# Filler products, reordered first tiles and an early scatter index in a one-core hybrid mixer and mixture-of-experts kernel

## The chip, the cores and the metric

The kernel runs on one core of a Trainium2 chip. The metric is the device time of one execution in microseconds (us), as the median of several runs; smaller is better. The engines are named as the profile names them: PE (TensorE products, with PEld for its weight loads), DVE (VectorE), ACT (ScalarE), POOL (GpSimd) and SP, which issues transfers; a q behind a name (PEldq, DVEq) is that engine's instruction sequencer.

## The reference, cut to what matters

One layer over 1,024 latent and 256 context tokens of 1,024 channels, in float32:

```python
sx1, cx1, gx1, sx2, cx2, gx2 = split(silu(c) @ w_mod + b_mod, 6)       # likewise for c_ctx
hx = rmsnorm(x, norm1) * (1 + cx1) + sx1                               # 1024 latent rows
hc = rmsnorm(ctx, norm1) * (1 + cc1) + sc1                             # 256 context rows
u, q, k, v, g, r = split(hx @ w_in)                                    # likewise hc @ w_in
y = concat(pool_mixer(u), gated_linear_attention(q, k, v, g, r)) @ w_out
x = x + gx1 * y
h2 = rmsnorm(x, norm2) * (1 + cx2) + sx2
# 16 experts, two per token; the chosen rows are sorted into blocks of 128
y = (silu(xblk @ w1[e]) * (xblk @ w3[e])) @ w2[e]
x = x + gx2 * scatter_add(weight * y)
out = rmsnorm(x, norm_f)
```

## The kernel before, in words

Every engine's program is written out by hand in its own block, and the engines meet at semaphores. Exact products are made from three float32r products: each operand is split into a high part (an ACT copy) and a low part (a DVE subtraction), and PE multiplies high by high, high by low and low by high.

**The first tiles.** A tile is 128 tokens. For a tile, ACT squares and sums the row (`square`), POOL makes the factor in two small steps (`pow_ready`), the row is scaled (`scale_rows`, DVE), PE transposes it (`turn_half`), and DVE (channels 0 to 511) or ACT (512 to 1023) applies the modulation while it leaves PSUM (`hx_out`); then `half_high` on ACT and `half_low` on DVE split it. The modulation itself comes from four products over slices of `w_mod` (`modulation(0)` to `(3)`, in the order of `MODS`), whose rows ACT copies out (`mod_out`) and PE turns into columns (`turn_mod`); `modulate(0)` on DVE needs the first two, `modulate(1)` the last two. The first two weight parts (value columns, 256 each) are split by `part_high` and `part_low`. The first four tiles (`NH`) are multiplied by channel halves: `half_proj(t)` takes channels 0 to 511 of both parts, `proj(n)` later the other half. SP issues all these loads in one list without waits, so they come in that order. From step 4 of `proj` on, DVE also sums the later modulation slices (`late_sum`), whose loads wait for its progress.

**The experts.** After the mixer and the routing, a loop over 16 pairs of blocks runs on PE, ACT, DVE and POOL; `last` is the number of blocks in it, known only at run time (22 here), and one last block follows the loop. Each engine tests `i + s < last` for both blocks of a pair. In a block PE multiplies by `w1`, `w3` and `w2`; ACT and DVE meanwhile split the next expert's weights (`high`, `low`); DVE weighs the result (`weigh`), and POOL copies the block's row numbers into `block_dst` and starts the scatter-add into `x_dram` (`add_rows`, line 690). `keep_busy(3)` puts three products without use in front of the first block. After the last scatter-add of the loop (`rows_added`), SP loads the eight row tiles back, ACT squares them, DVE normalises and SP stores them.

Of the kernel before, what the change touches and what calls it, by code (L numbers as in the profile page):

```python
# [24 lines left out]
I32 = mybir.dt.int32  # L25
# [5 lines left out]
P = 128  # L31
# [48 lines left out]
def hybrid_block(nc, x, c, ctx_in, c_ctx, w_mod, b_mod, norm1, norm2, w_in, w_gk2, b_gk, w_pool,  # L80
                 pool_scale, gla_gain, w_out, w_router, router_bias, w1, w3, w2, norm_f, inv_counts, out):
    with ExitStack() as stack:
# [116 lines left out]
        with nc.sbuf_tensor("lead_columns", [P, O_G + D], F32), \  # L199
# [65 lines left out]
            late_used macc_ready mrow_done mrow_ready m_chain bmod_loaded mrow_stored bcast_loaded g2_loaded nf_loaded  # L265
            ss_ready pow_ready scaled turned hx_a hx_v hx_high hx_low part_high part_split half_used wp_loaded
# [5 lines left out]
            u_high u_split wo_high wo_split g_high g_split y_done gated x2_ready ss2_ready pow2_ready hx2_ready hx2_turned hx2T_ready logit_done rl_out  # L272
            r_chain route_ready rank_done slots_done tok_table table_ready
# [8 lines left out]
        part_loaded, late_loaded, out_loaded = ([sem(f"{n}{i}") for i in range(2)] for n in ("part_loaded", "late_loaded", "out_loaded"))  # L282
# [24 lines left out]
        FIN_GROUPS = [(0, 1), (1, 1), (2, 2), (4, 2), (6, 2), (8, 1)]  # L307
# [3 lines left out]
        NV = 2 * NT  # L311
        group_no = {g: n for n, g in enumerate(groups)}
# [135 lines left out]
        block_dst = sb("block_dst", [P, 1], I32)  # L448
# [23 lines left out]
        def _(sp):  # L472
# [32 lines left out]
            load_part(0)  # L505
            load_part(1)
# [4 lines left out]
            load_last_mod(1)  # L511
            for t in range(NH, NT):
# [73 lines left out]
        def _(pool):  # L586
# [77 lines left out]
            for t in range(NX + 1):  # L664
# [5 lines left out]
                if t >= 1:  # L670
                    u = t - 1
                    pool.wait_ge(S["ss2_ready"], u + 1)
                    link(pool, bc, pool.tensor_scalar(stat[:, NT + u:NT + u + 1], stat[:, u:u + 1], 1.0 / D, EPS, ALU.mult, ALU.add))
                    pool.tensor_tensor(stat[:, 2 * NT + u:2 * NT + u + 1], stat[:, NT + u:NT + u + 1], expo[:, 0:1], ALU.pow)\
                        .then_inc(S["pow2_ready"], 1)
                    pool.wait_ge(S["pow2_ready"], u + 1)
# [12 lines left out]

            def add_rows(b, s):  # L690

                pool.tensor_copy(block_dst[:, :], slot_tok[:, bass.ds(b, 1)]).then_inc(S["dst_ready"], 1)  # L692
                pool.wait_ge(S["dst_ready"], b + 1)
                pool.sem_inc(S["load_seen"], 1)
                pool.indirect_dma_start(out=x_dram, out_offset=bass.IndirectOffsetOnAxis(ap=block_dst[:, :], axis=0),  # L695
# [12 lines left out]
            gather(2)  # L708
            pool.wait_ge(S["y_ready"], 4)
            add_rows(0, 0)  # L710
            with pool.Fori(0, NB // 2) as pair:
                i = pair * 2
                for s in range(2):
                    with pool.If(i + (s + 1) < last):
# [8 lines left out]
                        add_rows(b, 1 - s)  # L723
            pool.wait_ge(S["y_added"], 16 * last)
# [23 lines left out]
        def _(act):  # L748
# [46 lines left out]
            def part_high(m, i):  # L795
                act.wait_ge(part_loaded[m % 2], 16 * (m // 2 + 1))
# [48 lines left out]

            square(0)
# [15 lines left out]
            square(4)  # L862
            for t in range(NH):
                hx_out(t)
                half_high(t, 1)
# [58 lines left out]
            for t in range(NX + 2):  # L924
# [39 lines left out]
                if 1 <= t <= NX:  # L964
# [5 lines left out]
                    act.activation(hx2[:, w % 2, :], x2_of[w], ACT.Square, accum_out=stat[:, w:w + 1]).then_inc(S["ss2_ready"], 1)  # L970
# [46 lines left out]
            turn_out(0)  # L1017
            with act.Fori(0, NB // 2) as pair:
                i = pair * 2
                for s in range(2):  # L1020
                    with act.If(i + s < last):
                        b = i + s
                        e, word = entry(act, b)
                        with act.If(word > NE - 1):
                            place = [place_of(e, j) for j in range(3)]
                            arrived(0, e)
                            act.wait_ge(S["l1a_half"], b + 1)
                            act.sem_inc(S["load_seen"], 1)
                            high(0, place[0] * UNIT, 0)
                            gate_up(b)  # L1030
                            high(0, place[0] * UNIT, 1)
                            arrived(1, e)
                            act.wait_ge(S["l1b"], b + 1)
                            act.sem_inc(S["load_seen"], 1)
                            high(1, place[1] * UNIT, 0)
                            hidden_high(b, 0)
                            act.wait_ge(S["l1c"], b + 1)
                            act.sem_inc(S["load_seen"], 1)
                            high(1, place[1] * UNIT, 1)
                            turn_out(b + 1)  # L1040
                            hidden_high(b, 1)
                            arrived(2, e)
                            act.wait_ge(S["l2_half"], b + 1)
                            act.sem_inc(S["load_seen"], 1)
                            high(2, place[2] * UNIT, 0)
# [1063 lines left out]
```

## Time and profile before

| | before |
|---|---|
| median of 3 runs | 947.62 us (946.87 to 947.96) |
| the profiled execution | 947.57 us, span 945.8 us |
| PE busy | 881.1 us (93%) |
| DVE, ACT, POOL busy | 634.0 us (67%), 404.0 us (43%), 197.9 us (21%) |
| granted TensorE clock, mean | 0.972 |
| chain that ended last | PE 67%, DVE 13%, DMA 10%, ACT 4%, issue 3% |

The span runs from the first to the last instruction; 1.8 us of the profiled execution lie outside it. The granted clock is 1.00 at 2.4 GHz and 0.50 at 1.2 GHz. The chain is followed back from the last instruction, at each step to what released it; a busy share is an average over stages, and what an edit is worth is read from the stage in which it stands.

### The profile page before, as it was taken

The page shows a single profiled execution, that of the slowest core. Times are in us where ns is not written, and L with a number is a line of the kernel's source. Part 1 is how long each engine was busy: PE and PEld are TensorE (multiplying, and loading weights), DVE is VectorE, ACT ScalarE, POOL GpSimd, SP SyncE. Part 2 cuts the span into 40 slices and gives each one's busy share as a digit, 9 for nine tenths or more (in the row PEclk, how much of TensorE's full clock was granted, in tenths as well). Part 3 has the DMA queues.
Part 4 walks back from the last instruction along what each step waited for, and adds up shares of the span by engine and source line. Part 5 has one row for each costly group of instructions (what it writes and reads, how often), then busy time and mean ns, then how long its engine had stood idle before and what let it go on. Part 6 is the DMA issues. An engine that isn't in the chain of part 4 may idle for free.

```text
span 945.8 us, 15742 instructions
## 1 busy us (share of the span) xinstructions
PE 881.1 (93%) x5719; PEld 748.6 (79%) x5720; DVE 634.0 (67%) x877; ACT 404.0 (43%) x559; POOL 197.9 (21%) x215
## 2 busy tenths in 40 slices
PE   4999999999999899999989999999999999999880
PEld 1788877888897577887889888988888898898760
DVE  1658555689867547555884669499755755799943
ACT  3573365301224422221422456376542543676731
POOL 4232000000000110110011314144422313334233
PEclk9899999999999999999979999999999999999985
DMA  9845446502035033122957869799978769699775
GB/s 339 308 143 170 131 134 182 175 13 68 21 134 179 14 121 112 68 90 90 335 180 263 267 198 337 219 325 379 379 237 297 221 173 316 201 345 364 265 220 213
DMA packets 81253, 194.55 MB, mean 206 GB/s; under 512 B 4042, under 2 KB 12399, under 8 KB 81210
## 3 DMA queue, kind: packets, MB, share of 16 engines
q1 hardware_dynamic: 70624, 158.87, 47.8%
q0 software_dynamic: 7712, 25.10, 10.8%
q10 hardware_dynamic: 2874, 10.01, 2.7%
q8 instruction: 28, 0.46, 0.2%
q14 instruction: 15, 0.12, 0.0%
HBM read 168.53 MB, written 25.71 MB: 205 GB/s over the span
## 4 chain that ended last, share of the span: by engine, by line
PE 67%; DVE 13%; DMA 10%; ACT 4%; issue 3%; POOL 1%; SPq 1%; DVEq 0%; ACTq 0%; POOLq 0%
PE ps L2022 21%; PE ps L2033 7%; PE ps L1735 6%; PE ps L1732 6%; DMA raw<-in_w_dram 5%; PE ps L2038 3%; PE ps L1913 2%; PE ps L2016 2%; DMA arena<-in_x_dram 2%; PE ps L1904 1%; PE ps L1751 1%; PE ps L1906 1%; PE ps L1905 1%; DMA arena<-x_rows 1%; DVE arena L1199 1%
## 5 line engine op out<-in xcount | busy, mean ns | idle before, releaser
L2022 PE MATMUL ps<-w3h,xTh 128*128 128x256 f32 x368 | 105.9, 288 | 0.0
L2022 PE MATMUL ps<-w3h,xTl 128*128 128x256 f32 x368 | 104.1, 283 | 0.0
L2022 PE MATMUL ps<-w3l,xTh 128*128 128x256 f32 x368 | 104.1, 283 | 0.0
L1545 DVE TENSOR_TENSOR w1l<-raw,w1h 128x2048 fp32r<-128x2048 f32 x30 | 68.6, 2287 | 30.5 <-ACT w1h L989 30.5
L989 ACT ACTIVATE w1h<-raw 128x2048 fp32r (+1 forms) x32 | 61.1, 1912 | 60.2 <-PE ps L2038 31.7
L2022 PE MATMUL ps<-w2h,hTh 128*128 128x512 f32 x184 | 76.7, 417 | 1.9 <-DVE hTl L1558 1.5
L2033 PE MATMUL ps<-w1h,xTh 128*128 128x512 f32 x184 | 72.9, 396 | 3.0 <-issue 3.0
L989 ACT ACTIVATE w2h<-raw 128x2048 fp32r (+1 forms) x32 | 61.0, 1918 | 32.3 <-PE ps L2022 19.8
L2033 PE MATMUL ps<-w1l,xTh 128*128 128x512 f32 x184 | 72.6, 394 | 0.0
L2022 PE MATMUL ps<-w2l,hTh 128*128 128x512 f32 x184 | 72.2, 392 | 0.0
L2022 PE MATMUL ps<-w2h,hTl 128*128 128x512 f32 x184 | 72.1, 392 | 0.0
L1545 DVE TENSOR_TENSOR w2l<-raw,w2h 128x2048 fp32r<-128x2048 f32 x32 | 71.8, 2285 | 0.0
L1545 DVE TENSOR_TENSOR w3l<-raw,w3h 128x2048 fp32r<-128x2048 f32 x31 | 70.9, 2286 | 0.6 <-issue 0.3
L2022 PEld LDWEIGHTS ps<-w3l,xTh 128*128 128x128 f32 x368 | 70.5, 192 | 0.9
L2022 PEld LDWEIGHTS ps<-w3h,xTh 128*128 128x128 f32 x368 | 70.4, 191 | 0.9
L989 ACT ACTIVATE w3h<-raw 128x2048 fp32r (+1 forms) x32 | 61.2, 1916 | 22.0 <-PE ps L2022 18.6
L2022 PEld LDWEIGHTS ps<-w3h,xTl 128*128 128x128 f32 x368 | 70.4, 191 | 0.0
L695 POOL DMA_INDIRECT x_rows<-arena,block_dst x22 | 53.5, 2430 | 18.1 <-POOL block_dst L692 18.1
L1732 PE MATMUL ps<-high,hx_h 128*128 128x256 f32 x192 | 55.6, 290 | 0.4 <-DVE arena L1254 0.4
L1732 PE MATMUL ps<-high,hx_l 128*128 128x256 f32 x192 | 54.2, 282 | 0.0
L683 POOL COPY block_tok<-slot_tok 128x1 int32 (+1 forms) x22 | 24.9, 1131 | 137.6 <-PE ps L2016 137.6
L692 POOL COPY block_dst<-slot_tok 128x1 int32 (+1 forms) x22 | 28.9, 1313 | 112.8 <-DVE arena L1566 112.8
(350 smaller groups left out, 2200.1 us busy)
## 6 DMA issues: line engine op xcount, KB each, us to landing
raw<-in_w_dram SPq DMA_DIRECT2D x48, 2048.0 KB, 13.6
arena<-in_w_mod_dram SPq DMA_DIRECT2D x32, 512.0 KB, 3.9
arena<-in_x_dram SPq DMA_DIRECT2D x16, 512.0 KB, 9.7
arena<-in_w_in_dram SPq DMA_DIRECT2D x8, 1024.0 KB, 6.4
arena<-in_w_mod_dram SPq DMA_DIRECT2D x3, 2048.0 KB, 13.5
x_rows<-arena ACTq DMA_DIRECT2D x9, 512.0 KB, 3.9
hx_rows<-arena ACTq DMA_DIRECT2D x9, 512.0 KB, 4.4
wo_f<-in_w_out_dram SPq DMA_DIRECT2D x2, 2048.0 KB, 8.5
```

The source lines that it names most:

```text
L683: pool.tensor_copy(block_tok[:, :], slot_tok[:, bass.ds(b, 1)]).then_inc(S["tok_ready"], 1)
L692: pool.tensor_copy(block_dst[:, :], slot_tok[:, bass.ds(b, 1)]).then_inc(S["dst_ready"], 1)
L695: pool.indirect_dma_start(out=x_dram, out_offset=bass.IndirectOffsetOnAxis(ap=block_dst[:, :], axis=0), in_=ysb[:, s, :], in_offset=None, ...
L989: act.activation(half_of(j, w_hi[j][:, :], k), half_of(j, raw[:, bass.ds(base, UNIT)], k), ACT.Copy).then_inc(w_high[j], 1)
L1545: dve.tensor_tensor(half_of(j, w_lo[j][:, :], k), half_of(j, raw[:, bass.ds(base, UNIT)], k), half_of(j, w_hi[j][:, :], k).bitcast(F32), A ...
L1732: ins = pe.matmul(out_ap, hx[x_][:, t, k, :], w[w_][:, k, :], start=(k == 0 and i == 0), stop=(k == KC - 1 and i == 2 and (n % 2 == 1 or n ...
L1735: ins = pe.matmul(out_ap, w[w_][:, k, c * P:(c + 1) * P], hx[x_][:, t0:t0 + count, k, :], start=(k == 0 and i == 0), stop=(k == KC - 1 and ...
L1913: ins = pe.matmul(ps[:, 5 + h, :], g_f[:, t, (k - NG) * P:(k - NG + 1) * P], out_w[h][:, k, :], start=False, stop=(k == KC - 1))
L2016: ins = pe.transpose(ps[:, k // 4, (k % 4) * P:(k % 4 + 1) * P], xg[:, k * P:(k + 1) * P], ident[:, :])
L2022: ins = pe.matmul(out_ap, parts[l][:, lhs], w_parts[w][:, cols], start=start and n == 0, stop=stop and n == 2)
L2033: pe.matmul(ps[:, 2, :], xTh[:, k * P:(k + 1) * P], w[:, k * HALF:(k + 1) * HALF], start=(k == 0 and w is w1h), stop=False)
L2038: ins = pe.matmul(ps[:, 2, :], xTl[:, k * P:(k + 1) * P], w1h[:, k * HALF:(k + 1) * HALF], start=False, stop=(k == KC - 1))
```

## The change

- SP loads the two first weight parts by channel halves: both first halves where the parts stood, both second halves behind the last slices of `w_mod`.
- PE gets products of `ones` by `ones` without use (`warm`), 44 in all, in its waits up to the first tile; `modulation(1)` and its `turn_mod` come ahead of tile 1's transposes.
- `half_proj` becomes passes over the four channel blocks (`half_pass`): a pass of one high or low part at a time, each with its own wait; low-part passes of later tiles stand behind the high ones, and `modulation(2)` one place further on.
- Tile 1's rows are scaled on ACT (`scale_row`), not on DVE; ACT and DVE split the second weight halves after `mod_out(3)` and `modulate(1)`, between the second tile halves.
- POOL copies a block's row numbers one block ahead (`next_places`, two columns of `block_dst`); `add_rows` only waits for them.
- PE, ACT and DVE test the second block of a pair inside the first one's test. POOL does not.
- `keep_busy(4)` for `keep_busy(3)`; some semaphores are merged (`ss2_ready`, `pow2_ready`, `m_chain`, `r_chain`).

```diff
@@ sync
+            def load_lead(m, i):
+                ks = slice(4 * i, 4 * i + 4)
+                col = parts[m][1]
+                sp.dma_start(raw_for(m).rearrange("p (k n) -> p k n", k=KC)[:, ks, :], win_v[:, ks, col:col + HC])\
+                    .then_inc(part_loaded[m] if i else lead_loaded[m], 16)
...
-            load_part(0)
-            load_part(1)
+            load_lead(0, 0)
+            load_lead(1, 0)
             load_rows(2)
             load_rows(3)
             load_mod(1)
             load_last_mod(0)
             load_last_mod(1)
+            load_lead(0, 1)
+            load_lead(1, 1)
@@ gpsimd
+            def next_places(b, s):
+                pool.tensor_copy(block_dst[:, s:s + 1], slot_tok[:, bass.ds(b, 1)]).then_inc(S["dst_ready"], 1)
             def add_rows(b, s):
-                pool.tensor_copy(block_dst[:, :], slot_tok[:, bass.ds(b, 1)]).then_inc(S["dst_ready"], 1)
                 pool.wait_ge(S["dst_ready"], b + 1)
...
                         add_rows(b, 1 - s)
+                        next_places(b + 1, s)
@@ scalar
+            def scale_row(t):
+                act.wait_ge(S["pow_ready"], t + 1)
+                act.activation(rows[t], rows[t], ACT.Copy, scale=stat[:, 2 * NT + t:2 * NT + t + 1]).then_inc(S["row_scaled"], 1)
...
             part_high(0, 0)
+            scale_row(1)
             half_high(0, 0)
             part_high(1, 0)
             square(2)
+            square(3)
             half_high(1, 0)
-            square(3)
             half_high(2, 0)
+            half_high(3, 0)
+            mod_out(2)
+            mod_out(3)
             part_high(0, 1)
-            mod_out(2)
-            half_high(3, 0)
+            hx_out(0)
+            half_high(0, 1)
             part_high(1, 1)
-            mod_out(3)
+            hx_out(1)
+            half_high(1, 1)
             square(4)
...
@@ tensor
+            def warm(n):
+                for _ in range(n):
+                    pe.matmul(ps[:, 5, 0:P], ones[:, :], ones[:, :], start=True, stop=True)
+            pe.wait_ge(S["consts"], 6)
+            warm(14)
             pe.wait_ge(S["small_loaded"], 16 * 7)
             pe.transpose(ps[:, 7, 0:85], small_rows[:, :], ident[0:85, 0:85]).then_inc(S["small_turned"], 1)
+            warm(4)
...
             modulation(0)
+            warm(8)
             turn_half(0, 0)
             turn_mod(0)
+            warm(6)
             modulation(1)
+            warm(5)
+            turn_mod(1)
+            warm(5)
             turn_half(1, 0)
-            turn_mod(1)
+            warm(2)
...
+            def half_pass(t, h, x_, w_):
+                if x_ == 1:
+                    pe.wait_ge(S["hx_low"], half_no(t, 0))
+                elif h == 0 and w_ == 0:
+                    pe.wait_ge(S["hx_high"], half_no(t, 0))
+                if t == 0 and x_ == 0:
+                    pe.wait_ge(S["part_split" if w_ else "part_high"], split_no(h, 0))
...
-            half_proj(0)
+            half_highs(0)
             turn_half(2, 0)
-            half_proj(1)
+            half_highs(1)
+            half_lows(1)
+            turn_half(3, 0)
             modulation(2)
-            turn_half(3, 0)
-            half_proj(2)
+            half_highs(2)
             turn_mod(2)
             modulation(3)
+            half_lows(2)
             turn_half(0, 1)
             turn_mod(3)
-            half_proj(3)
+            half_highs(3)
+            half_lows(3)
...
-            keep_busy(3)
+            keep_busy(4)
             with pe.Fori(0, NB // 2) as pair:
                 i = pair * 2
-                for s in range(2):
-                    with pe.If(i + s < last):
-                        e, _ = entry(pe, i + s)
-                        expert(i + s, e, 2 * i + (2 * s + 2), True)
+                with pe.If(i < last):
+                    e, _ = entry(pe, i)
+                    expert(i, e, 2 * i + 2, True)
+                    with pe.If(i + 1 < last):
+                        e, _ = entry(pe, i + 1)
+                        expert(i + 1, e, 2 * i + 4, True)
```

PE at the start of the program, before, from the transpose of the small vectors (`small_rows`, in `arena`) on; `32x512 x8` is a modulation, `128x128 x4` a tile half, `128x2 x4` a `turn_mod`, and `high`, `low_even` are the first weight part:

```order
L1626 MATMUL ps<-ident,arena 128x85
L1669 MATMUL ps<-arena 32x512 x8
L1652 MATMUL ps<-ident,arena 128x128 x4
L1680 MATMUL ps<-sel,arena 128x2 x4
L1669 MATMUL ps<-arena 32x512 x8
L1652 MATMUL ps<-ident,arena 128x128 x4
L1680 MATMUL ps<-sel,arena 128x2 x4
L1751 MATMUL ps<-high,hx_h 128x256
L1751 MATMUL ps<-low_even,hx_h 128x256
L1751 MATMUL ps<-high,hx_l 128x256
```

and the same place now:

```order
L1658 MATMUL ps<-ones 128x128 x8
L1693 MATMUL ps<-ident,arena 128x128 x4
L1721 MATMUL ps<-sel,arena 128x2 x4
L1658 MATMUL ps<-ones 128x128 x6
L1710 MATMUL ps<-arena 32x512 x8
L1658 MATMUL ps<-ones 128x128 x5
L1721 MATMUL ps<-sel,arena 128x2 x4
L1658 MATMUL ps<-ones 128x128 x5
L1693 MATMUL ps<-ident,arena 128x128 x4
L1658 MATMUL ps<-ones 128x128 x2
L1797 MATMUL ps<-high,hx_h 128x256 x4
L1797 MATMUL ps<-low_even,hx_h 128x256 x4
```

The second `turn_mod` has moved ahead of tile 1's transposes, and the first four products of the tile need only high parts.

ACT from `half_high(1, 0)` to `hx_out(1)`, before (L788 is `half_high`, L765 `square`, L799 `part_high`, L772 `mod_out`, L781 `hx_out`):

```order
L788 ACTIVATE hx_h<-hx_f 128x512
L765 ACTIVATE arena,stat<-arena 128x1024
L788 ACTIVATE hx_h<-hx_f 128x512
L799 ACTIVATE high<-arena 128x1024
L772 ACTIVATE arena<-ps 128x512
L788 ACTIVATE hx_h<-hx_f 128x512
L799 ACTIVATE high_v<-arena 128x1024
L772 ACTIVATE arena<-ps 128x512
L765 ACTIVATE arena,stat<-arena 128x1024
L781 ACTIVATE hx_f<-ps,mod,a 128x128 x4
L788 ACTIVATE hx_h<-hx_f 128x512
L781 ACTIVATE hx_f<-ps,mod,a 128x128 x4
```

and now, down to `hx_out(2)`:

```order
L802 ACTIVATE hx_h<-hx_f 128x512 x3
L786 ACTIVATE arena<-ps 128x512 x2
L816 ACTIVATE high<-arena 128x1024
L795 ACTIVATE hx_f<-ps,mod,a 128x128 x4
L802 ACTIVATE hx_h<-hx_f 128x512
L816 ACTIVATE high_v<-arena 128x1024
L795 ACTIVATE hx_f<-ps,mod,a 128x128 x4
L802 ACTIVATE hx_h<-hx_f 128x512
L779 ACTIVATE arena,stat<-arena 128x1024
L795 ACTIVATE hx_f<-ps,mod,a 128x128 x4
```

One weight split (`high_v`) and `square(4)` now stand behind the first `hx_out`, where they stood ahead of it.

## Rows read from the trace of the kernel before

**Rows 1.** Chain that ended last, 0 to 66 us: start us, us, what.

```profile
17.37 1.16 ACT arena L765 x2
...
22.38 1.37 DVE hx_f L1087 x4
...
25.54 4.97 PE ps L1751 x24
...
47.01 1.51 ACT hx_f L781 x4
```

**Rows 2.** Stretches: us, busy PE, PEld, DVE, ACT, POOL (count), PEclk, DMA share, GB/s.

```profile
19.00:20.00 1.00, 0.68 (x4) 0.00 (x0) 0.45 (x1) 0.18 (x1) 0.51 (x1) 0.76 1.10 349
...
22.00:23.00 1.00, 0.00 (x0) 0.00 (x0) 0.93 (x6) 0.00 (x0) 0.00 (x0) 0.95 1.05 389
...
29.00:30.00 1.00, 1.00 (x8) 1.00 (x8) 0.96 (x2) 0.00 (x0) 0.92 (x2) 0.64 1.05 387
```

**Rows 3.** Timeline of PE: start us, us, line, operation, tiles, count [idle before <-releaser].

```profile
9.49 3.47 PE L1669 MATMUL ps<-arena 128*32 128x512 f32 x16 [0.84 <-DMA arena<-in_w_mod_dram]
...
14.17 0.95 PE L1680 MATMUL ps<-sel,arena 128*128 128x2 f32 x8
16.10 3.58 PE L1669 MATMUL ps<-arena 128*32 128x512 f32 x16 [0.98 <-DMA arena<-in_w_mod_dram]
...
33.75 1.92 PE L1669 MATMUL ps<-arena 128*32 128x512 f32 x16
```

**Rows 4.** Timeline of PE around the routing and the first block: products without use.

```profile
472.14 6.27 PE L1956 MATMUL ps<-wp,ones 128*128 128x128 f32 x54
...
490.42 1.49 PE L1956 MATMUL ps<-wp,ones 128*128 128x128 f32 x6
...
491.92 0.79 PE L2033 MATMUL ps<-w1h,xTh 128*128 128x512 f32 x1
```

**Rows 5.** Timeline of ACT and DVE, 23 to 50 us.

```profile
23.78 0.63 ACT L788 ACTIVATE hx_h<-hx_f 128x512 fp32r<-128x512 f32 x1 [2.33 <-DVE hx_f L1087]
24.32 1.04 ACT L799 ACTIVATE high_v<-arena 128x1024 fp32r<-128x1024 f32 x1
...
32.27 0.75 DVE L1080 TENSOR_SCALAR arena<-arena,stat 128x1024 f32<-128x1024 f32 x1
...
44.20 1.51 ACT L781 ACTIVATE hx_f<-ps,mod,a 128x128 f32<-128x128 f32 x4 [0.72 <-ACT arena L765]
```

**Rows 6.** Timeline of POOL: the two small steps of a row factor.

```profile
18.69 0.19 POOL L649 TENSOR_SCALAR stat<-stat 128x1 f32<-128x1 f32 x1 [5.86 <-ACT arena L765]
18.96 0.55 POOL L652 TENSOR_TENSOR stat<-stat,expo 128x1 f32<-128x1 f32 x1
...
26.56 1.39 POOL L649 TENSOR_SCALAR stat<-stat 128x1 f32<-128x1 f32 x1 [7.04 <-ACT arena L765]
```

**Rows 7.** Timeline of DVE, POOL and SP at the last scatter-add of the loop.

```profile
896.15 1.41 DVE L1566 SCALAR_TENSOR_TENSOR arena<-ps,slot_w,arena 128x512 f32<-128x512 f32 x2
897.47 4.48 DVE L1545 TENSOR_TENSOR w2l<-raw,w2h 128x2048 fp32r<-128x2048 f32 x2
897.96 1.84 POOL L692 COPY block_dst<-slot_tok 128x1 int32 x1 [14.18 <-DVE arena L1566]
...
900.62 2.80 POOL L695 DMA_INDIRECT x_rows<-arena,block_dst  x1 [0.82 <-POOL block_dst L692]
...
910.12 4.09 SPq L576 DMA_DIRECT2D arena<-x_rows  x8
```

**Rows 8.** The scatter-add's issues over the run: duration ns min/median/max, first and last start us.

```profile
L695 POOL DMA_INDIRECT x_rows<-arena,block_dst x22: 1597/2810/2823, 513.9 to 900.6; - x22
```

**Rows 9.** Chain that ended last, behind the last scatter-add of the loop.

```profile
913.77 11.28 DMA arena<-x_rows
```

**Rows 10.** Timeline of PE at the start of the block behind the loop.

```profile
898.99 0.47 PE L2033 MATMUL ps<-w1h,xTh 128*128 128x512 f32 x1 [2.97 <-issue]
```

**Rows 11.** Line 2081 (the test of a block) on PE's sequencer, 893 to 894 us: duration ns.

```profile
L2081 PEldq COMPARE_BRANCH  x2: 208/209/210, 893.5 to 893.8; - x2
```

More of the change, by code:

```diff
@@ L795, in part_high @@
             def part_high(m, i):
-                act.wait_ge(part_loaded[m % 2], 16 * (m // 2 + 1))
+                if m < 2 and i == 0:
+                    act.wait_ge(lead_loaded[m], 16)
+                else:
+                    act.wait_ge(part_loaded[m % 2], 16 * (m // 2 + 1))
                 if m >= 2:
@@ L1017, in _, with block @@
             turn_out(0)
+            def block(b):
+                e, word = entry(act, b)
+                with act.If(word > NE - 1):
+                    place = [place_of(e, j) for j in range(3)]
+                    arrived(0, e)
+                    act.wait_ge(S["l1a_half"], b + 1)
+                    act.sem_inc(S["load_seen"], 1)
+                    high(0, place[0] * UNIT, 0)
+                    gate_up(b)
+                    high(0, place[0] * UNIT, 1)
+                    arrived(1, e)
+                    act.wait_ge(S["l1b"], b + 1)
+                    act.sem_inc(S["load_seen"], 1)
+                    high(1, place[1] * UNIT, 0)
+                    hidden_high(b, 0)
+                    act.wait_ge(S["l1c"], b + 1)
+                    act.sem_inc(S["load_seen"], 1)
+                    high(1, place[1] * UNIT, 1)
+                    turn_out(b + 1)
+                    hidden_high(b, 1)
+                    arrived(2, e)
+                    act.wait_ge(S["l2_half"], b + 1)
+                    act.sem_inc(S["load_seen"], 1)
+                    high(2, place[2] * UNIT, 0)
+                    act.wait_ge(S["l2_done"], b + 1)
+                    act.sem_inc(S["load_seen"], 1)
+                    high(2, place[2] * UNIT, 1)
+                with act.Else():
+                    gate_up(b)
+                    hidden_high(b, 0)
+                    act.wait_ge(S["l1c"], b + 1)
+                    turn_out(b + 1)
+                    hidden_high(b, 1)
@@ L1018, in _ @@
             with act.Fori(0, NB // 2) as pair:
                 i = pair * 2
-                for s in range(2):
[L1021 to L1045, printed above, removed]
-                            act.wait_ge(S["l2_done"], b + 1)
-                            act.sem_inc(S["load_seen"], 1)
-                            high(2, place[2] * UNIT, 1)
-                        with act.Else():
-                            gate_up(b)
-                            hidden_high(b, 0)
-                            act.wait_ge(S["l1c"], b + 1)
-                            turn_out(b + 1)
-                            hidden_high(b, 1)
@@ L1056, in _ @@
+                with act.If(i < last):
+                    block(i)
+                    with act.If(i + 1 < last):
+                        block(i + 1)
             gate_up(last)
@@ L1119, in _ @@
             scale_rows(0)
-            scale_rows(1)
             modulate(0)
@@ L1573, in _, with block @@
             low(2, 2 * UNIT, 0, 1)
+            def block(b, s):
+                e, word = entry(dve, b)
+                with dve.If(word > NE - 1):
+                    place = [place_of(e, j) for j in range(3)]
+                    low(0, place[0] * UNIT, e + 1, 0)
+                    hidden(b, 0)
+                    low(0, place[0] * UNIT, e + 1, 1)
+                    hidden_low(b, 0)
+                    hidden(b, 1)
+                    low(1, place[1] * UNIT, e + 1, 0)
+                    hidden_low(b, 1)
+                    turn_out(b + 1)
+                    low(1, place[1] * UNIT, e + 1, 1)
+                    weigh(b, s)
+                    low(2, place[2] * UNIT, e + 1, 0)
+                    low(2, place[2] * UNIT, e + 1, 1)
+                with dve.Else():
+                    hidden(b, 0)
+                    hidden_low(b, 0)
+                    hidden(b, 1)
+                    hidden_low(b, 1)
+                    turn_out(b + 1)
+                    weigh(b, s)
@@ L1602, in finish @@
+                with dve.If(i < last):
+                    block(i, 0)
+                    with dve.If(i + 1 < last):
+                        block(i + 1, 1)
             def finish(t, src, dst):
@@ L1613, in _ @@
                     dve.wait_ge(S["rows_added"], 1)
-                    weigh(last, 0, None)
+                    weigh(last, 0)
                     dve.wait_ge(S["y_ready"], 2 * last + 4)
```

109 lines of the change are left out of this document (45 added, 64 removed).

## The prediction

> **What bounds the kernel now.** I read the page first: PE is busy for 93% of the span, so a part that takes PE's waits away can gain a few microseconds at most. Then the chain of waits, in order of time. It shows three stretches. Up to 25.5 us the chain is loads, ACT, DVE and single PE steps, and PE's first large product starts at 25.54 [rows 1]. From there to 897 us it is mostly PE, with stretches in which ACT or DVE feeds it (47 to 58 us: ACT [rows 1]). Behind 897 us it is the last scatter-add of the loop, the loads of the eight row tiles and the stores [rows 7, 9]. The change works on the first and the last stretch; between them all starts hang on earlier events, not on the time since launch, so what is won early should arrive late.
>
> Next the granted clock in the first stretch. It rises within 19 to 20 us, at the end of `modulation(1)`, falls at the end of 22 to 23 us, when PE has sat idle, and rises again at 29.7 (0.64 in that window) [rows 2]. The windows ahead of 16 us print 1.00, but `modulation(0)` took 3.47 us there, like `modulation(1)` at 0.50 (3.58) and unlike `modulation(2)` at 1.00 (1.92) [rows 3]; so I take PE as slow there too.
>
> **Part one, the start.** Before, the first tile's 24 products begin at 25.54 and take 4.97 us, mostly at the slow clock [rows 1, 2]. Now:
> - A filler costs 6.27 / 27 = 0.23 us at the fast clock [rows 4]. The first 14 start when `ones` is set and end before the small vectors arrive if the clock rises on the way. They and the next 12 fall into waits and cost nothing; their cover is the wait for the first slices of `w_mod`.
> - `turn_mod(0)` ends at 14.17 + 0.95 = 15.1 [rows 3]. Six fillers take it to 16.5, while the slices land at 16.1: 0.4 us lost. `modulation(1)` takes 1.92 instead of 3.58 and ends at 18.4, not 19.7.
> - Its copy on ACT stands behind `square(1)`, which ends at 17.37 + 1.16 = 18.5 [rows 1]: the row's load is late next. From the end of `modulation(1)` to DVE's first `hx_out` were 22.38 - 19.68 = 2.7 us [rows 1, 3], with tile 1's transposes ahead of `turn_mod(1)`; five fillers in their place make the same delay. So `hx_out(0)` starts at 18.5 + 2.7 = 21.2.
> - It takes 1.37 [rows 1], the high part on ACT 0.63 [rows 5], and the first pass needs no low part: it starts at 23.2, which is 2.3 us early. The first tile's products then follow DVE's splits and end at about 26.5, not 30.5.
> - Tile 2 stops this. Its `square` comes behind ACT's second weight split (1.04 [rows 5]) and ends at 25.3; POOL's two steps take 0.19 + 0.55 at best, and the first once took 1.39, 1.2 more, beside DVE's work [rows 6]; DVE, which needed 25.54 - 23.75 = 1.8 us for a weight and a tile split [rows 1], has a second weight split (about 1.1, an estimate from ACT's 1.04) and `hx_out(1)` ahead and is free at 22.6 + 1.8 + 1.1 + 1.3 = 26.8; the scaling takes 0.75 [rows 5]. So PE turns tile 2 at 27.5. Before, it came behind the first tile's products at 30.5, so this is 3.0 us early.
> - From there PE has the same products to do, and `hx_out(0)` of the second halves on ACT starts about 3.0 us early, at 41.2 instead of 44.20 [rows 5]. But ACT is the chain then [rows 1], and two pieces have moved from in front of this point to behind it: a weight split (1.04 [rows 5]) and `square(4)` (1.16, as `square(1)` [rows 1]). A wait goes: `hx_out(1)` started at 47.01, while ACT was free at 44.20 + 1.51 + 0.63 = 46.3 [rows 1, 5], so 0.7. Net 3.0 - 1.0 - 1.2 + 0.7 = **1.5 us**, and this is what goes on.
>
> Scaling tile 1 on ACT instead of DVE, and the two extra loads on SP's list (of the same bytes), I cost at nothing: ACT is waiting for `hx_out(0)` then, and the second weight halves, behind all of `w_mod` in the list, are wanted only after 38 us. If that cover is gone, each costs about 1 us. Bounds for the part: 0.3 us of gain if POOL's step is held up each time as at 26.56, and 3.0 if ACT has room for the moved pieces. I take 1.5, since the ACT rows have almost no gaps from 47 us.
>
> **Part two, the last scatter-add.** DVE finishes the block's rows at 896.15 + 1.41 = 897.56. POOL then copies the row numbers: 1.84 us, from 897.96 to 899.80, and the scatter-add is issued at 900.62 and runs to 903.42 [rows 7]. The copy is one element wide; it ends 0.1 us behind DVE's first subtraction over `w2` (897.47 + 4.48/2 = 899.7), so it waited for that. Likewise the issue takes 2.80 us here and 1.60 at best [rows 8]; it stretches over the end of the second subtraction (901.95 + 1.47 = 903.42). Now the copy is done a block ahead. The issue comes to POOL at 898.0 to 898.8 (0.4 us behind the rows, or the 0.82 between copy and issue on top), inside the first subtraction, and if it gets in where the copy got in, it runs from 899.7 and ends at 899.7 + 1.5 = 901.2: **2.2 us** early. The eight loads at 910.12 and what follows [rows 7, 9] move with it. Bounds: 0 if POOL is let in only behind the second subtraction, 1.84 + 0.82 = 2.7 if nothing holds it. I take 2.2 because the copy is the nearest row.
>
> The Trainium skill (SBUF — State Buffer, "SBUF: two separate sides") calls the port that DVE and POOL share an exclusive lock, held for a whole instruction, and says of transfers issued by POOL that their descriptors cannot be written while DVE holds it. On the copy the trace agrees (899.80 against 899.7). By the second sentence the issue would be held until 901.95 as before and the gain would be 0, which is the second rival.
>
> **Part three, the rest.** A fourth `keep_busy` product at the slow clock costs 1.49 / 3 = 0.5 us, and the first block's product follows the third directly at 491.92 [rows 4]. But the slow clock then covers less useful work, which would run at twice the speed a little later; so half of it, 0.2 us slower, between -0.2 (the clock rises sooner) and 0.5. Nesting the tests saves PE five tests in the five empty pairs behind block 22, at least 5 x 0.21 = 1.0 of the 2.97 us that PE loses ahead of the last block [rows 10, 11]. I cost it at nothing, because the chain there runs through scatter-add and loads [rows 7, 9], not PE; if these come earlier, an earlier last block keeps ACT free for them. In full pairs there are as many tests as before. The earlier copies in the other 21 blocks are worth nothing, since no product waits for a scatter-add.
>
> **Sum.** 1.5 + 2.2 - 0.2 = 3.5 us. The profiled execution took 947.57, almost the median (947.62): **944.1 us**.
>
> **The rivals.**
> - Forecast as above, 0.64: 942.4 to 945.6.
> - The issue is held until DVE's second subtraction ends, so part two gives nothing. For it: the 2.80 us of nearly all issues. Against: the copy got in between. 947.57 - 1.5 + 0.2 = 946.3. Chance 0.13.
> - ACT or the loads eat the start: part one gives 0.3, and the time is 947.57 - 0.3 - 2.2 + 0.2 = 945.3. For it: ACT full from 47 us. Chance 0.12.
> - The change does not keep the clock up: it rises with the first 14 fillers but falls during the small steps around 14 us. For it: it fell at the end of 22 to 23, with only such steps behind the last large product at 19.7 [rows 2, 3]; against: that took 3 us, here they are 2 us. `modulation(1)` then takes 3.58, 1.7 more, and the start is worth nothing: 947.57 - 2.2 + 0.2 = 945.6. Chance 0.05.
> - Slower: the fillers never raise it. Then they are in the way: 32 slow ones ahead of `modulation(1)` and 12 behind it, 0.43 to 0.50 each, push the first tile from 25.54 to about 32, and the time is 947.57 + 6.5 - 2.2 + 0.2 = 952.1. It decides where `modulation(1)` begins after 18 us. Against: such products ran at 0.23 each [rows 4]. Chance 0.06.
>
> **How the numbers follow.** About 0.2% (1.9 us) can be told from no change, so faster means under 945.7. The forecast gives nearly all of its 0.64 to that, the third and fourth case some 0.1; slower is the last case and a remainder. So 0.72 faster, 0.21 the same, 0.07 slower. The range 942.4 to 946.4 takes in the forecast, most of the second case and the third and fourth, and leaves out the slow case and a gain of both upper bounds.
>
> **What would show it.** In the profile of the changed kernel: `modulation(1)` near 1.9 us; the first product with `high` near 23.2 and fast; ACT's second-half `hx_out(0)` near 41; the first `late_sum` 1.5 us early; no copy between the last `weigh` and the scatter-add's issue, with that issue ending 3.6 us after the rows, not 5.9; the row loads 2 us closer to it. Wrong would be: products of 0.41 us at 23 us, an issue that ends with the second subtraction, or a stretch between 60 and 890 us that is longer by more than 0.5 us.

## Result and profile after

The changed kernel takes **943.31 us** (median of 11 runs, 941.04 to 946.35) beside 947.89 for the kernel before (11 runs, 946.60 to 949.41): ratio 0.9949 [0.9936, 0.9962], 4.8 us faster. Here and below a gain is worked out from the ratio, which is not that of the two medians (these differ by 4.6 us). A second comparison, told below as `changed_again`, gave 946.24 beside 947.81, ratio 0.9978 [0.9965, 0.9991], 2.1 us. Both are faster and both medians lie in the forecast range. The forecast gain of 3.5 us lies between the two, in neither interval (3.6 to 6.1 us and 0.9 to 3.3); the intervals do not overlap, and why the gain differs between the two comparisons is open. The profiled execution took 945.67 us (span 943.9), 2.4 us above the first median: compared profile to profile, the change shows 1.9 us only.

The page of the changed kernel, its span and busy times:

```profile
span 943.9 us, 15884 instructions
PE 892.9 (95%) x5809; PEld 762.2 (81%) x5810; DVE 633.7 (67%) x876; ACT 405.7 (43%) x560; POOL 175.2 (19%) x216
PE 76%; DVE 11%; DMA 5%; ACT 3%; issue 2%; POOL 1%; SPq 0%; ACTq 0%; DVEq 0%; POOLq 0%
```

The last line is the chain's share by engine: PE had 67% of it before, and DMA 10%.

PE's timeline at the start of the changed kernel (start, duration, both us):

```profile
2.76 5.55 PE L1658 MATMUL ps<-ones 128*128 128x128 f32 x28 [2.76 <-POOL ones L602]
...
9.64 1.92 PE L1710 MATMUL ps<-arena 128*32 128x512 f32 x16
...
16.56 1.92 PE L1710 MATMUL ps<-arena 128*32 128x512 f32 x16
...
23.25 0.74 PE L1797 MATMUL ps<-high,hx_h 128*128 128x256 f32 x4 [0.56 <-ACT hx_h L802]
...
26.04 0.64 PE L1797 MATMUL ps<-high_v,hx_l 128*128 128x256 f32 x4
27.41 0.66 PE L1693 MATMUL ps<-ident,arena 128*128 128x128 f32 x4 [0.72 <-DVE arena L1110]
```

Both modulations now take 1.92 us where they took 3.47 and 3.58 [rows 3]; the first tile's products start at 23.25, not 25.54, and are over at 26.7. Tile 2 is turned at 27.4; in the profile of before it was turned here:

```profile
30.35 0.60 PE L1652 MATMUL ps<-ident,arena 128*128 128x128 f32 x4
```

DVE, POOL and SP in the changed kernel at the last scatter-add of the loop, the answer to [rows 7] (L1594 is `weigh`, L706 the scatter-add, L581 the load of the final norm's row, L584 the row loads):

```profile
897.61 1.41 DVE L1594 SCALAR_TENSOR_TENSOR arena<-ps,slot_w,arena 128x512 f32<-128x512 f32 x2
898.93 4.48 DVE L1573 TENSOR_TENSOR w2l<-raw,w2h 128x2048 fp32r<-128x2048 f32 x2
900.11 2.55 POOL L706 DMA_INDIRECT x_rows<-arena,block_dst  x1 [16.62 <-issue]
902.11 1.35 POOL L700 COPY block_dst<-slot_tok 128x1 int32 x1
...
903.51 0.35 SPq L581 DMA_DIRECT2D arena<-in_norm_f_dram  x1
907.32 5.28 SPq L584 DMA_DIRECT2D arena<-x_rows  x8
```

and the scatter-add and the last row load in its chain, the answer to [rows 9], from issue to landing:

```profile
900.11 7.13 DMA x_rows<-arena,block_dst
...
912.10 11.10 DMA arena<-x_rows
```

In the profile of before, SP's load of the final norm's row (L573 there) and the scatter-add in the chain were:

```profile
902.05 0.35 SPq L573 DMA_DIRECT2D arena<-in_norm_f_dram  x1
```

```profile
900.62 9.44 DMA x_rows<-arena,block_dst
```

Counted from the end of `weigh` (899.02; before 897.56), the issue ends after 3.64 us instead of 5.86, and the rows have landed (907.24; before 910.06) after 8.22 us instead of 12.50.

**Where the start's gain went.** I set equal DVE instructions of both profiles side by side: the changed kernel is 1.91 us early at 57 us (the first `late_sum`), 1.52 at 63, 0.84 at 74, 0.35 from 88 to 312, then 0.65 late to 475 and 1.8 late at 516; only the end turns it round. Three of these steps stand in the granted clock (PEclk, third number from the end) of the changed kernel:

```profile
66.00:72.00 6.00, 3.26 (x11) 1.31 (x12) 4.39 (x9) 4.21 (x9) 2.07 (x3) 0.73 0.39 115
72.00:78.00 6.00, 6.00 (x38) 6.00 (x38) 5.29 (x10) 2.48 (x4) 0.00 (x0) 0.70 0.55 165
306.00:312.00 6.00, 4.24 (x25) 2.41 (x24) 4.50 (x7) 5.24 (x9) 1.24 (x2) 0.93 0.00 0
312.00:318.00 6.00, 5.80 (x19) 3.96 (x18) 5.76 (x9) 2.79 (x4) 0.00 (x0) 0.79 0.00 0
480.00:496.00 16.00, 14.84 (x70) 14.39 (x71) 13.41 (x20) 2.31 (x2) 3.23 (x3) 0.57 0.28 84
```

The profile of before has 1.00 in the first four of these windows and 0.68 in the last; two of them:

```profile
72.00:78.00 6.00, 6.00 (x48) 5.70 (x48) 5.21 (x11) 2.37 (x4) 0.50 (x1) 1.00 0.67 202
480.00:496.00 16.00, 14.72 (x73) 13.29 (x73) 14.27 (x19) 2.31 (x2) 3.85 (x3) 0.68 0.36 124
```

Is that the change, or the execution? The experiments answer it in part, since some of them leave this stretch as it was.

### The profile page after: what moved, and what is told of

Its sections match the earlier page's. It is cut to its first block, busy times and chain, and to the rows that moved or that the text cites. A ratio compares the mean times of both kernels' runs of the same rounds, so it can differ in the third digit from the quotient of the medians.

```text
span 943.9 us, 15884 instructions
## 1 busy us (share of the span) xinstructions
PE 892.9 (95%) x5809; PEld 762.2 (81%) x5810; DVE 633.7 (67%) x876; ACT 405.7 (43%) x560; POOL 175.2 (19%) x216
## 4 chain that ended last, share of the span: by engine, by line
PE 76%; DVE 11%; DMA 5%; ACT 3%; issue 2%; POOL 1%; SPq 0%; ACTq 0%; DVEq 0%; POOLq 0%
PE ps L2084 25%; PE ps L2095 8%; PE ps L1778 7%; PE ps L1781 6%; PE ps L2100 4%; PE ps L1975 2%; PE ps L2078 2%; DMA raw<-in_w_dram 2%; PE ps L1966 2%; PE ps L1967 1%; PE ps L1968 1%; DMA arena<-x_rows 1%; DVE arena L1228 1%; PE ps L1918 1%; PE ps L2011 1%
## 5 line engine op out<-in xcount | busy, mean ns | idle before, releaser
L706 POOL DMA_INDIRECT x_rows<-arena,block_dst x22 | 49.9, 2268 | 128.4 <-issue 122.5
L691 POOL COPY block_tok<-slot_tok 128x1 int32 (+1 forms) x22 | 27.4, 1245 | 158.0 <-PE ps L2078 158.0
L1185 DVE SCALAR_TENSOR_TENSOR wp<-arena,silu_c,wp 128x512 f32<-128x512 f32 x56 | 42.0, 750 | 11.3 <-DMA arena<-in_w_mod_dram 9.0
```

What stands on the lines that cost most here:

```text
L691: pool.tensor_copy(block_tok[:, :], slot_tok[:, bass.ds(b, 1)]).then_inc(S["tok_ready"], 1)
L1185: ins = dve.scalar_tensor_tensor(out=macc, in0=w, scalar=silu_c[:, k:k + 1], in1=macc, op0=ALU.mult, op1=ALU.add)
```

## Experiments

All times are medians; a ratio is to the kernel before in the same comparison, with its 95% interval.

### The parts by themselves

`places_alone`: the kernel before with the early copy of row numbers only.

```diff
+            def next_places(b, s):
+                pool.tensor_copy(block_dst[:, s:s + 1], slot_tok[:, bass.ds(b, 1)]).then_inc(S["dst_ready"], 1)
             def add_rows(b, s):
-                pool.tensor_copy(block_dst[:, :], slot_tok[:, bass.ds(b, 1)]).then_inc(S["dst_ready"], 1)
...
                         add_rows(b, 1 - s)
+                        next_places(b + 1, s)
```

> The kernel before, with only the row numbers of the scatter-add copied one block ahead (two columns of block_dst). The forecast's part two alone: 2.2 us faster, so a ratio near 0.9977, with the issue of the last scatter-add ending 3.6 us behind the first weigh row of the last block's predecessor, not 5.9. Rival: the profile of the changed kernel shows the scatter-add landing 8.2 us behind the weighing, where it was 12.5, so the part is worth up to 4.3 us (0.9955) and nearly the whole result comes from here. Second rival: the port is held, no gain, 1.000.

Measured: 944.93 beside 948.46 us, 0.9962 [0.9947, 0.9976]: 3.6 us, between 2.3 and 5.0. The issue ends 3.65 us behind `weigh`, as forecast, but the term of 2.2 us lies just outside the interval. The profiled execution (947.89) was the slowest of its six, and its chain at the end shows why:

```profile
898.93 2.84 issue
901.76 3.60 PE ps L2039 x8
...
922.32 1.41 DVE arena L1572 x2
...
925.07 7.18 DVE arena L1610 x6
...
932.27 3.11 DMA out_dram<-arena
```

No scatter-add and no row load stands in this chain: with the rows landed early, PE's 2.84 us ahead of the last block, and its products behind them, set the end in this execution.

`nested_alone`: the kernel before with the nested tests only.

```diff
-                for s in range(2):
-                    with pe.If(i + s < last):
+                with pe.If(i < last):
...
+                    with pe.If(i + 1 < last):
```

> The kernel before, with only the second test of a pair inside the first. The forecast costs it at nothing: 1.000, because the chain at the end runs through the scatter-add and the loads of the row tiles. Rival: the last block's products are on the path, and the 1.0 us of five tests that TensorE saves ahead of it arrives at the end: 0.999.

Measured: 948.15 beside 948.46 us, 1.0004 [0.9992, 1.0016]: nothing, as forecast. PE's wait ahead of the last block is nevertheless shorter by 1.8 us than in [rows 10], more than the five tests' 1.0:

```profile
897.94 0.47 PE L2039 MATMUL ps<-w1h,xTh 128*128 128x512 f32 x1 [1.15 <-issue]
```

`start_alone`: the changed kernel with the copy, the tests and `keep_busy` put back; its diff is that of the change without these.

> The changed kernel with the scatter-add's copy, the tests and keep_busy as they were before: only the start is changed (fillers, loads by halves, passes, splits). The forecast's part one: 1.5 us faster (0.9984), and what is won at 58 us arrives at the end. Rival: it is eaten on the way (in the changed kernel's profile 1.9 us are won at 58 us and 0.35 are left at 90 us, where TensorE's clock fell at 66 to 78 us): 0 to 0.4 us, ratio 0.9996 to 1.000.

Measured: 947.41 beside 948.46 us, 0.9989 [0.9980, 0.9999]: 1.0 us, between 0.1 and 1.9. Forecast and rival both lie inside.

`busy3`: the changed kernel with one product less.

```diff
-            keep_busy(4)
+            keep_busy(3)
```

> The changed kernel with three keep_busy products ahead of the first expert block, as before, instead of four. By the forecast's part three the fourth costs 0.2 us, so against the kernel before this should be 0.2 us faster than the changed kernel: a difference of 0.0002 in ratio, that is the changed kernel's 0.9949 within the interval. Rival: the fourth product raises the clock earlier and helps: this one is then slower than the changed kernel by up to 0.5 us.

Measured: 945.00 beside 948.46 us, 0.9961 [0.9947, 0.9974], inside the spread of the changed kernel's own two results. The fourth product can't be told from nothing.

**These kernels as second profiles of before.** `places_alone` and `nested_alone` have the code of before up to 490 us. The first `late_turn` product in the profile of before:

```profile
71.35 1.02 PE L1786 MATMUL ps<-wp,ones 128*1 128x512 f32 x2 [2.26 <-DVEq L1161]
```

In these two it is, first `nested_alone`, then `places_alone`:

```profile
72.10 1.87 PE L1792 MATMUL ps<-wp,ones 128*1 128x512 f32 x2 [2.26 <-DVEq L1164]
```

```profile
72.14 1.82 PE L1792 MATMUL ps<-wp,ones 128*1 128x512 f32 x2 [2.26 <-DVEq L1167]
```

and in the changed kernel:

```profile
69.84 1.87 PE L1845 MATMUL ps<-wp,ones 128*1 128x512 f32 x2 [2.26 <-DVEq L1190]
```

The product's 1.87 us instead of 1.02 show that the clock falls at this wait of 2.26 us without the change too. Both kernels were 1.4 us behind the profile of before at 77 us, and `norm_behind` (below) 0.6, with the same code: that profile was an early execution. Against `nested_alone` the changed kernel is 2.3 us early here and 1.8 from 102 to 309 us.

The two later steps, from 306 to 318 us and from 480 to 496, go with the new start in these profiles. Of the six with it, and without the fillers of `hold_mid`, five (not `busy3`) show a fall in the first window and 0.57 to 0.60 in the second; the four with the old start show no fall and 0.68. Against `nested_alone` the first costs these five 0.8 to 1.0 us and the second 0.8. The second loss stands in one group of slot products, first in the changed kernel, then in `nested_alone`:

```profile
482.23 1.89 PE L2063 MATMUL ps<-slotv,onehot 128*128 128x32 f32 x8 [0.99 <-DVE onehot L1535]
```

```profile
483.04 1.06 PE L2007 MATMUL ps<-slotv,onehot 128*128 128x32 f32 x8 [0.99 <-DVE onehot L1510]
```

That the new start causes them is not shown: the wait ahead of the first fall is 1.75 us in all ten profiles, and `busy3`, which differs from the changed kernel only behind these places, has neither.

### The scatter-add's landing

In the profile of before SP issues the load of the final norm's row at 902.05, while POOL's issue still runs until 903.42 [rows 7]; in the changed kernel the load comes at 903.51, behind the end of that issue at 902.66. `norm_behind` is the kernel before with this load put behind the scatter-add:

```diff
-            sp.dma_start(nfb, norm_f...).then_inc(S["nf_loaded"], 16)
             sp.wait_ge(S["rows_added"], 1)
+            sp.dma_start(nfb, norm_f...).then_inc(S["nf_loaded"], 16)
```

> The kernel before with one line moved: the load of norm_f's row (512 KB, broadcast) is issued behind the wait for the last scatter-add instead of ahead of it. Theory: in the kernel before this load is issued at 902.05, while POOL's issue is still under way until 903.42, so its transfers come first and the scatter-add waits for them: it lands 6.6 us behind the end of its issue, where it takes 4.6 in the changed kernel. Here it should land 4.6 us behind the end of its issue with the copy still in place; of these 2 us some 1.3 come back because the 512 KB now lie ahead of the row loads, so the time is 0.7 us better, ratio 0.9993. Rival: the landing has nothing to do with that load and stays at 6.6 us; the ratio is then 1.000 to 1.001.

Measured: 947.46 beside 948.66 us, 0.9986 [0.9972, 1.0000]. Its timeline at that place, and the scatter-add in its chain:

```profile
896.72 1.41 DVE L1566 SCALAR_TENSOR_TENSOR arena<-ps,slot_w,arena 128x512 f32<-128x512 f32 x2
...
901.20 2.79 POOL L695 DMA_INDIRECT x_rows<-arena,block_dst  x1 [0.82 <-POOL block_dst L692]
```

```profile
901.20 7.40 DMA x_rows<-arena,block_dst
```

The issue ends at 903.99, 5.86 us behind `weigh` as before, and the rows land at 908.60, 4.61 us behind the issue's end instead of 6.64. The theory holds: 2.0 us of the landing were the norm's load. Of these, 1.1 us are lost again behind it in this profile, where 1.3 were expected: the last of the eight row loads lands only 1.0 us nearer. ACT squares the last row tile as soon as it has landed, first in the profile of before, then here:

```profile
925.07 1.06 ACT L1063 ACTIVATE arena<-arena 128x1024 f32<-128x1024 f32 x1 [0.71 <-DMA arena<-x_rows]
```

```profile
924.67 1.06 ACT L1063 ACTIVATE arena<-arena 128x1024 f32<-128x1024 f32 x1
```

That is 27.5 and 26.5 us behind the end of `weigh` (897.56 and 898.13). The time, 1.3 us better (0 to 2.7), fits this and the forecast of 0.7.

### The fillers

`no_fillers`: the changed kernel without its 44 `warm` products, timed twice.

```diff
-            warm(14)
...
-            warm(4)
...
```

> The changed kernel without its 44 fillers; loads, passes and orders stay. Theory: the clock is what opens the start. Without it modulation(1) takes about 3.5 us instead of 1.92, the first tile's 24 products run at the slow clock and end near 28.7 us instead of 26.5, tile 2 is turned at 28.7 instead of 27.4, and 1 to 1.5 us of the start's gain are lost: a ratio to the kernel before near 0.9962, where the changed kernel had 0.9949. Rival: ACT and DVE set the pace from 27 us on, the fillers are worth at most 0.3 us, and the ratio stays 0.9949 to 0.9952.

> The changed kernel as it is, so that it and its variants are timed on one chip. Theory: its profile fell in an execution with more clock falls than most, so that a second profile is nearer to the median; time again about 4.6 us below the kernel before, ratio 0.9945 to 0.9955. Rival: part of the first result was the chip's, and it is 0.996 to 0.997 here.

> The changed kernel without its 44 fillers, beside the changed kernel on one chip. Theory from the timed runs: the fillers are worth 1 to 3 us, so this is slower than the changed kernel by 0.001 to 0.003 in ratio. Rival from the profile of the first such run, where the clock rose within modulation(1) without fillers and the stretch behind 85 us started within 0.5 us of the changed kernel's: less than 0.5 us.

Measured: first 946.44 beside 948.66 us, 0.9980 [0.9963, 0.9996]; then 946.94, 0.9990 [0.9974, 1.0006], beside 0.9978 for the changed kernel in the same comparison. Without fillers both results are slower than with them, by 1.1 us in the same comparison, but those intervals overlap. The two profiles show what differs. In the first the clock rose without fillers; PE's timeline of `no_fillers`, then of `no_fillers_again`:

```profile
15.76 1.92 PE L1708 MATMUL ps<-arena 128*32 128x512 f32 x16 [0.38 <-DMA arena<-in_w_mod_dram]
...
22.58 1.23 PE L1790 MATMUL ps<-high,hx_h 128*128 128x256 f32 x4 [0.62 <-ACT hx_h L802]
```

```profile
15.62 3.59 PE L1708 MATMUL ps<-arena 128*32 128x512 f32 x16 [0.40 <-DMA arena<-in_w_mod_dram]
...
23.72 1.22 PE L1790 MATMUL ps<-high,hx_h 128*128 128x256 f32 x4 [1.02 <-ACT hx_h L802]
```

The first tile's products ran slow in both, at 1.23 and 1.22 us for four instead of 0.74. At 122 us these two executions are 2.2 and 0.4 us ahead of `nested_alone`; the changed kernel's two are 1.8 and 2.2. So where `modulation(1)` ran at the fast clock, the start was as early without fillers as with them. Where it did not, little was left, and against the profile of before, itself 1.4 us ahead of `nested_alone`, nothing (1.0 us late); what the orders, loads and passes win by themselves at the slow clock is not shown. That the fillers take away the executions in which the clock rises late is read from two profiles only, but the spread fits: 5 of 24 runs without fillers took over 949 us, and the longest of 23 with them 947.29. `changed_again`, the changed kernel as it is, gave 0.9978: neither theory's number, with the rival nearer. Its profile (946.50 us) has the clock at 0.67 and 0.76 in the windows from 66 to 78, so the falls of the first profile were no exception, and that theory fell.

### Holding the clock later

`hold_mid`: the changed kernel with fillers in three later waits of PE (the second number is the PSUM bank).

```diff
             def turn_rows(t):
-                pe.wait_ge(S["scaled"], t)
...
+                if t == NH:
+                    warm(5, 7)
+                pe.wait_ge(S["scaled"], t)
...
             def late_turn(i):
...
-                pe.wait_ge(S["macc_ready"], i + 1)
                 if i == 0:
                     pe.wait_ge(S["hx_a"], NH)
+                    warm(9, 7)
+                pe.wait_ge(S["macc_ready"], i + 1)
...
             def turn_outputs(t):
+                if t == 0:
+                    warm(7, 4)
```

> The changed kernel with 21 more fillers in three later waits of TensorE: 5 ahead of the first full tile's transposes (1.27 us of wait at 65 us), 9 ahead of the first late_turn (2.26 us at 67 us) and 7 ahead of the first turned outputs (1.75 us at 308 us). Theory: the clock falls in these waits in most executions and costs about 0.8 us at 70 to 78 us and 0.5 to 1.0 at 310 to 316; with fillers it stays up, and the time is 1 to 1.5 us below the changed kernel, ratio near 0.9936. Rival: the stretch behind these waits is set by DVE and the late loads, so that what the clock gives is lost at the next wait: no difference, 0.9949.

`hold_all` is `hold_mid` with `keep_busy(4)` in the wait between the two groups of slot products and with 31 for `keep_busy(27)` ahead of them; it was timed twice. `hold_gather` is `hold_all` with `keep_busy(8)` ahead of the wait for the first block's rows.

> As hold_mid, and with 8 more keep_busy products in the two waits for the slots (about 0.97 and 0.99 us, at 479 and 481 us). Theory: the clock then stays up through the 32 products of one-hot tables, which take 5.9 to 7.0 us, mostly slow, and the first expert block starts up to 1 us earlier: ratio 0.0005 to 0.001 below hold_mid. Rival: the gather of the first block's rows lands when it did (PE waited 0.28 us for it in the kernel before), so nothing is gained behind it: as hold_mid.

> The changed kernel with 21 fillers in three later waits and 8 more keep_busy products in the waits for the slots, beside the changed kernel on one chip. Theory: as in its profile, it is 1.5 us early at 85 us and 0.8 us more behind 490 us, so faster than the changed kernel by about 2 us, 0.002 in ratio. Rival from the first timing (0.9953): no difference, as what is early on TensorE waits later for loads.

> As hold_all_again, with 8 more keep_busy products behind the 32 one-hot products, in the 1.86 us in which TensorE waits for the first block's gathered rows. Theory: the clock is then up when the first expert block starts, and its products, slow from 488 to 491 us, gain up to 1 us: 0.001 below hold_all_again. Rival: the first block's products wait for DVE's low parts there (0.52 us in the profile), so no difference.

Measured: `hold_mid` 945.59 us, 0.9963 [0.9945, 0.9981]; `hold_all` 944.37, 0.9953 [0.9935, 0.9970], and again 943.05, 0.9960 [0.9943, 0.9976]; `hold_gather` 944.49, 0.9963 [0.9944, 0.9981]. In the profile of `hold_all` the clock does what was meant, here from 66 to 78 and 312 to 318 us:

```profile
66.00:72.00 6.00, 5.81 (x43) 4.64 (x43) 5.03 (x10) 3.79 (x9) 2.07 (x3) 1.00 0.41 120
72.00:78.00 6.00, 6.00 (x53) 6.00 (x52) 5.25 (x9) 3.01 (x6) 1.85 (x2) 1.00 0.46 139
...
312.00:318.00 6.00, 6.00 (x25) 3.37 (x24) 4.78 (x7) 1.19 (x1) 0.00 (x0) 1.00 0.00 0
```

It is 3.4 us ahead of `nested_alone` from 82 to 450 us (the changed kernel 1.8, then 0.8) and 2.5 to 800 us, in the experts. The time follows less clearly: `hold_mid` missed its 0.9936; beside the changed kernel on one chip 943.05 against 946.24 us, but the intervals overlap, and over both comparisons (0.9953 and 0.9960 against 0.9949 and 0.9978) no gain is shown. `hold_gather` is a miss: in its profile 2.2 us are lost between 489 and 550 us, and the time is no better. Its eight products came while the clock was at 0.50 and took 3.76 us, where PE's wait for the rows had been 0.53 us in `hold_all_again`; so they pushed back the transposes behind them, first `hold_gather`, then `hold_all_again`:

```profile
486.65 3.76 PE L2023 MATMUL ps<-wp,ones 128*128 128x128 f32 x16
490.21 1.90 PE L2086 MATMUL ps<-ident,arena 128*128 128x128 f32 x8
```

```profile
486.92 1.97 PE L2085 MATMUL ps<-ident,arena 128*128 128x128 f32 x8 [0.53 <-DMA arena<-hx_rows,block_tok]
```

## Why the prediction was right, and where not

**The total.** Forecast 944.1 us, 3.5 us faster; measured 4.8 and 2.1. The sign is right and the size is near. The parts alone gave 3.6 + 1.0 - 0.4 = 4.2, of which the last, the nested tests, can't be told from nothing (-1.5 to 0.8). So the sum is partly luck: the scatter-add brought 1.4 more than its term and the start 0.5 less. Nor do the times show that the start adds anything in the full kernel: the interval of the scatter-add alone (2.3 to 5.0) overlaps those of both results.

**Part one, step by step.** The step table, forecast and profile of after: `modulation(1)` 16.5 to 18.4, 16.56 to 18.48; DVE's `hx_out(0)` 21.2, 21.17; first product 23.2, 23.25; last of the tile 26.5, 26.7; tile 2 turned 27.5, 27.41; ACT's second-half `hx_out(0)` 41.2, 40.92; first `late_sum` 1.5 us early, 1.91. The clock stayed up through all of it. The working was right to 0.5 us in this profile, and the slow rival (fillers that never raise the clock) is out.

**The step that failed: "what is won early should arrive late".** The text named a stretch between 60 and 890 us that is longer by more than 0.5 us as a sign of being wrong, and it came: from 1.91 early at 57 to 1.5 late before the end. Part of this is the comparison: the profile of before was itself 1.4 us early at 77 us against two other profiles of the same code there, and 0.6 against a third. The rest stands in those profiles too. `start_alone` is 2.9 us ahead of `nested_alone` at 102 us, 2.0 at 320, 1.1 at 489 and 1.0 at 600, and 1.0 us is what it gained in time (0.1 to 1.9, which does not rule out the 1.5). Both losses stand where the granted clock is lower, and in `hold_all`, with the clock at 1.00 up to 450 us, the lead of 3.4 us lasts as long. So starts do hang on events, but how fast PE works behind a wait hangs on the clock there, and the prediction put that at nothing. One wait did get longer by the earlier start, that ahead of the fifth tile's transposes, first in the changed kernel, then in `nested_alone` (0 in the profile of before):

```profile
66.48 1.09 PE L1671 MATMUL ps<-ident,arena 128*128 128x128 f32 x8 [1.27 <-DVE arena L1110]
```

```profile
68.75 1.09 PE L1639 MATMUL ps<-ident,arena 128*128 128x128 f32 x8 [0.21 <-DVE arena L1083]
```

Whether that brings on the later falls is open.

**Part two: right mechanism, term too small.** The issue got in between DVE's two subtractions: it ends at 902.66, 1.49 us behind the first one's end (898.93 + 2.24 = 901.17), as the copy and the issue did before. It ended 0.75 us ahead of the end of the second subtraction at 903.41, so the rival at 946.3 us is out. The Trainium skill (SBUF — State Buffer, "SBUF: two separate sides") says that POOL cannot write a transfer's descriptors while DVE holds the port that the two share; the prediction read this as a hold to the end of the second subtraction, and the trace does not agree with that reading. Not in the sum were two terms. The scatter-add no longer stands behind the norm's load: 6.64 - 4.58 = 2.1 us more, shown by `norm_behind`. And the row loads took longer: 15.9 us from the first issue to the last landing instead of 14.9 [rows 7, 9]. It was 15.6 to 16.3 in seven of the nine profiles with nested tests and early copies, but 14.6 and 14.7 in the other two, so why is open; the 1.1 us that `norm_behind` lost again stand at the same place. So 2.2 + 2.1 - 1.0 = 3.3 us, against 3.6 measured (2.3 to 5.0). I had taken the end of the issue for the end of the matter. The Trainium skill (Perfetto Trace Analysis, "Per-instruction lifecycle: what the profiler-reported window actually captures") says that a DMA's data movement lies outside the recorded instruction; these rows agree: the end of the recorded issue gained 2.2 us and the landing 4.3.

**Part three.** The nested tests are worth nothing alone, as forecast, but "costed at nothing, because the chain there runs through scatter-add and loads" holds only while the rows are late. With the copy early and the tests not nested, one profile shows PE as the chain to the end. How much of the full change's time the tests then carry was not timed. `keep_busy(4)` at +0.2 us is neither confirmed nor refuted.

## What to carry to other kernels

When a transfer becomes due earlier, look at what else stands on the queues at both times: half of the earlier landing came from a load that it got ahead of, and the loads behind it took 1.0 us longer. A product without use is cheap only where it ends inside the wait (in `hold_gather` it did not), and what it bought here looks more like steadiness than speed: check the granted clock at the next long wait before counting an early start as won. And where single executions of one kernel spread over 5 us, take a second profile of the same code, best an experiment that leaves the stretch alone, before explaining a microsecond.

## What was not expected of the hardware

- The granted clock falls at different places in executions of the same code. From 72 to 78 us it was 1.00 in the profiles of before and of `norm_behind` and 0.72 in those of `places_alone` and `nested_alone`; the stretch behind it came 0.7 us later in these two than in the others.
- Without fillers `modulation(1)`, of the same instructions, took 1.92 us in one execution and 3.59 in another.
- A load issued on SP 1.4 us ahead of the end of POOL's scatter-add issue delayed the landing by 2.0 us. With that load ahead the rows landed 6.6, 6.8 and 7.8 us behind the issue's end (before, `nested_alone`, `start_alone`), and 4.5 to 4.8 in the other eleven profiles.
